# A hybrid decoder layer on eight cores: VectorE makes every low part of the weights, the softmax becomes one fused instruction per head, and GpSimd's part goes

### What is the reference?

```python
u = rms_norm(h, norm_mix_g);  proj = einsum('bsd,de->bse', u, w_in)      # 1024 -> 3*512 + 512 + 2*128
y_conv = gate_b * causal_dwconv(gate_c * hc, conv_w)                     # 3 taps, 512 channels
q = rms_norm(q per head, q_norm_g);  k = rms_norm(k per head, k_norm_g)  # 8 query heads, 2 key heads of 64
logits = einsum(q, k) * 64 ** -0.5 + bias          # window of 128, blocks of 128 queries x 256 keys
logits = where(valid, logits, -1e30)               # in the band, and key_pos >= 0
m = maximum(max(logits), sink)
p = exp(logits - m);  denom = sum(p) + exp(sink - m)
y_attn = einsum(p / denom, v)
y = concatenate([rms_norm(y_conv, g_conv), rms_norm(y_attn, g_attn)])
h = h + einsum('bse,ed->bsd', y, w_out)
u = rms_norm(h, norm_ffn_g);  up = causal_dwconv(einsum(u, w_up), ffn_conv_w) + ffn_conv_b   # 1024 -> 5632
g, val = up[..., :2816], up[..., 2816:]
h = h + einsum('bsf,fd->bsd', silu(g) * val, w_down)
```

### What does the change do?

1. **All low parts on DVE.** `rest_on_vector`, `weight_rest` and POOL's queue of subtractions are gone; `unit_rest` on DVE makes every unit's low part in one instruction, and one semaphore `w_split` counts them in order. In the first phase every unit from 3 on stands at 2u - 4.5 in the list.
2. **Softmax.** Scores stay unscaled; bias rows are stored times 8. Per head one fused instruction reads scores and bias, adds, scales by -1/8, writes the negated logits, and gives the row minimum with the negated sink as start. The sink is a 257th column of the logits (written by POOL), so ACT's row sum has it already. Exponentials use scale -1. Gone: mask (988), maximum (990), 992, 996, 1005, 712.
3. **Edge mask.** ACT adds it once to the bias of a head half, behind the exponentials of the block-1 step of that half; block 1 therefore comes before block 0 (`ATTENTION`). The halo bias is copied by ACT with the mask in it.
4. **Short convolution.** The first tap goes to ACT (`first_tap`), the other two stay on DVE as a step of their own, and the product with rstd is left out: the branch norm takes the factor out again, and its epsilon is started in the square sum from the first statistic by one ACT instruction (`y_square_sum` in `root`).
5. **Scores.** The matmuls of the two key heads (rows 0 to 63 and 64 to 127 of PE) alternate (`paired_passes`) where each head's had stood together.
6. **Bias load.** ACT issues it behind the rounding of the last x tile; SP goes from unit 4 to unit 5 directly.

```diff
-def rest_on_vector(u):
-    if u < U_UP + SLOTS - 1:
-        return u < HALVED or u in EARLY_ON_VECTOR
-    return u >= U_DOWN or u % 2 == 0
-ATTENTION = ((0, 0), (1, 0), (0, 1), None, (1, 1))
+ATTENTION = ((1, 0), (0, 0), (1, 1), None, (0, 1))
...
-    steps += [(2 * u - 4.5, "weight_rest", u) for u in range(HALVED, U_OUT + SLOTS - 1) if rest_on_vector(u)]
+    steps += [(2 * u - 4.5, "weight_rest", u) for u in range(HALVED, U_OUT + SLOTS - 1)]
...
+        steps += [(end - 1.8, "first_tap", j), (end - 1.4, "other_conv_taps", j)]
...
-            for u in range(UNITS):
-                if not rest_on_vector(u):
-                    weight_rest(pool, u, rest_by_pool, POOL_STEP)
+            for a in range(STEPS):
+                if buffer_before(a) is not None:
+                    pool.wait_ge(turned, 2 * buffer_before(a) + 2)
...
+                pool.tensor_copy(logits[:, :, logits.shape[2] - 1], neg_sinks[:, first:first + n]) \
+                    .then_inc(sink_set, 1)
...
+            def paired_passes(groups):
+                for o, hi, _, a_hi, _ in groups:
+                    pe.matmul(o, hi, a_hi, start=True, stop=False)
+                for o, hi, _, _, a_lo in groups:
+                    pe.matmul(o, hi, a_lo, start=False, stop=False)
+                for o, _, lo, a_hi, _ in groups:
+                    mm = pe.matmul(o, lo, a_hi, start=False, stop=True)
...
-                            pe.wait_ge(*rest_done(u))
+                            pe.wait_ge(w_split, u + 1)
...
+                if index == ST_MIX:
+                    act.activation(y_square_sum[:, :], psum[:, STAT_BANK, TX - T:TX], ACT.Identity,
+                                   bias=conv_eps[:, :], scale=EPS * CONV_WIDTH / P).then_inc(conv_floor_set, 1)
...
+                if data == BIAS_AFTER:
+                    act.wait_ge(rows_stored, 16)
+                    act.dma_start(bias[:, :, :], bass.AP(tensor=bias_rows.tensor, offset=0,
...
             def unit_rest(u):
-                if u < UNITS and rest_on_vector(u):
-                    weight_rest(dve, u, rest_by_vector, KD * P)
...
+                dve.wait_ge(w_hi_done, u + 1)
+                dve.tensor_tensor(w_lo[:, u % SLOTS, 0:n], w_raw[:, u % RAW_SLOTS, 0:n],
+                                  w_hi[:, u % SLOTS, 0:n].bitcast(F32), ALU.subtract).then_inc(w_split, 1)
...
+                for m in range(n):
...
+                    last = dve.tensor_tensor_reduce(logits[:, m, 0:keys], scored, added, -1.0 / SCORE_SCALE,
+                                                    neg_sinks[:, sink:sink + 1], ALU.add, ALU.min,
+                                                    neg_top[:, a, m:m + 1])
```

196 lines of the change are left out of this document (98 added, 98 removed).

### What does the profiler show before the change?

The page is one execution under the profiler, slowest core; times in us unless marked ns, Lnnn a source line. Parts: engine busy times, 40 slices in busy tenths (PEclk is TensorE's granted clock), DMA queues, the critical chain, the costliest instruction groups (busy, mean ns, idle before and its releaser), DMA issues.

```text
span 328.6 us, 6034 instructions; the slowest of 8 cores (325.3 to 328.6 us)
## 1 busy us (share of the span) xinstructions
PE 305.6 (93%) x2409; PEld 298.7 (91%) x2409; DVE 253.2 (77%) x407; ACT 181.3 (55%) x325; POOL 143.7 (44%) x107
## 2 busy tenths in 40 slices
PE   8776879998896899699999999999999999999996
PEld 6775879998796899599999999999999999999996
DVE  2890689999958689759999999999999995554520
ACT  3733766775654485376666666666666653344310
POOL 4755473363644389626556474655647000000000
PEclk9599797999999999789999999999999999999999
DMA  6987525052423325516555546455555658777400
GB/s 173 256 227 279 190 76 185 2 192 66 129 73 122 127 69 193 192 64 191 194 193 189 184 157 203 168 193 192 190 189 139 181 162 264 217 210 204 140 19 16
DMA packets 17688, 52.62 MB, mean 160 GB/s; under 512 B 1875, under 2 KB 5244, under 8 KB 17660
## 3 DMA queue, kind: packets, MB, share of 16 engines
q1 hardware_dynamic: 17644, 52.22, 50.7%
q10 hardware_dynamic: 16, 0.01, 0.0%
HBM read 51.16 MB, written 1.06 MB: 159 GB/s over the span
## 4 chain that ended last, share of the span: by engine, by line
PE 71%; DVE 21%; DMA 4%; ACT 3%; issue 1%; ACTq 0%; POOL 0%; POOLq 0%
PE psum L448 23%; PE psum L450 22%; PE psum L449 22%; DMA w_raw<-w_main 4%; DVE square_sum L873 3%; DVE u_lo L1045 3%; DVE u_lo L879 2%; DVE scratch L937 1%; PE psum L622 1%; DVE g_lo L1017 1%; DVE w_lo L853 1%; DVE w_lo L365 1%; DVE scratch L921 1%; DVE top L990 1%; PE psum L463 1%
## 5 line engine op out<-in xcount | busy, mean ns | idle before, releaser
L365 POOL TENSOR_TENSOR w_lo<-w_raw,w_hi 128x512 fp32r<-128x512 f32 x88 | 133.4, 1540 | 106.1 <-ACT w_hi L667 106.1
L448 PE MATMUL psum<-u_hi,w_hi 128*128 128x258 f32 (+2 forms) x496 | 148.2, 299 | 9.3 <-DVE scratch L904 3.9
L450 PE MATMUL psum<-u_hi,w_lo 128*128 128x258 f32 (+2 forms) x496 | 144.1, 291 | 0.0
L449 PE MATMUL psum<-u_lo,w_hi 128*128 128x258 f32 (+2 forms) x496 | 143.8, 290 | 0.0
L667 ACT ACTIVATE w_hi<-w_raw 128x1024 fp32r<-128x1024 f32 (+1 forms) x91 | 93.9, 1033 | 38.6 <-PE psum L450 24.7
L448 PEld LDWEIGHTS psum<-u_hi,w_hi 128*128 128x128 f32 x496 | 96.6, 195 | 11.8 <-DVE scratch L904 4.2
L449 PEld LDWEIGHTS psum<-u_lo,w_hi 128*128 128x128 f32 x496 | 97.1, 196 | 0.5
L450 PEld LDWEIGHTS psum<-u_hi,w_lo 128*128 128x128 f32 x496 | 96.8, 195 | 0.0
L365 DVE TENSOR_TENSOR w_lo<-w_raw,w_hi 128x1024 fp32r<-128x1024 f32 (+1 forms) x47 | 56.8, 1213 | 20.9 <-ACT w_hi L667 20.8
L448 PE MATMUL psum<-g_hi,w_hi 128*128 128x256 f32 (+1 forms) x240 | 67.7, 282 | 3.2 <-DVE g_lo L941 3.1
L450 PE MATMUL psum<-g_hi,w_lo 128*128 128x256 f32 (+1 forms) x240 | 67.2, 280 | 0.0
(11 more groups left out here) (131 smaller groups left out, 278.6 us busy)
## 6 DMA issues: line engine op xcount, KB each, us to landing
w_raw<-w_main SPq DMA_DIRECT2D x67, 512.0 KB, 3.3
w_raw<-w_down SPq DMA_DIRECT2D x16, 448.0 KB, 4.4
w_raw<-w_down SPq DMA_DIRECT2D x8, 512.0 KB, 4.4
w_raw<-w_main SPq DMA_DIRECT2D x6, 256.0 KB, 7.3
x_gains<-x SPq DMA_DIRECT2D x7, 193.0 KB, 5.9
bias<-bias_rows SPq DMA_DIRECT2D x1, 1024.0 KB, 12.5
out<-h SPq DMA_DIRECT2D x8, 128.0 KB, 4.4
x_gains<-x SPq DMA_DIRECT2D x1, 197.0 KB, 4.9
```

Of the source, the lines that this page charges most:

```text
L365: rest = engine.tensor_tensor(w_lo[:, u % SLOTS, part], w_raw[:, u % RAW_SLOTS, part], w_hi[:, u % SLOTS, part].bitcast(F32), ALU.subtract)
L448: pe.matmul(o, hi, a_hi, start=first, stop=False)
L449: pe.matmul(o, hi, a_lo, start=False, stop=False)
L450: return pe.matmul(o, lo, a_hi, start=False, stop=last)
```

### How long did it take before?

| | us |
|---|---|
| median of 2 runs | 330.67 (330.42 to 330.92) |
| the profiled execution | 330.36 |
| its span on the slowest core (core 0) | 328.6 |
| the other cores' spans | 325.3 to 327.5 |

### What happened to the run time?

New time over old: 0.970, so faster.

The changed kernel takes **320.5 us** (median, 319.64 to 322.04), the kernel before 330.72 beside it: a ratio of 0.970 with a 95% interval of 0.968 to 0.973. That is 10.2 us less. The forecast was 313.9 us with a range of 307 to 322, so the sign and the range held and the gain of 16.5 us was 6 us too large.

What follows compares the result with a forecast made beforehand. PE was taken to bound the kernel from 143 us on, so gains must come earlier, from 23.6 us of idle and half clock; 5.7 + 4.5 + 2.0 + 2.0 + 1.5 + 0.8 = 16.5 off 330.36 gave 313.9, range 307 to 322.

Steps and rivals of the forecast that it cites:

- the pauses only move: Rival: POOL's former work blocks in DVE's order, only boundary and half the start gain stay; 320 to 327 us, chance 0.10.
- Output to up-projection: 130 to 143 us: without POOL's stretch DVE keeps up and PE's pause and half clock go; gain 5.7, bounds 3 and 6.5.
- Start: 17 to 45 us: bias in ACT's queue brings unit 6 and the first root earlier; gain 4.5, from 1.0 of clock and 3.5.
- heads to first score: 45 to 55 us: stretch goes, extra units stand where DVE waited for ACT's roots; gain 2.0, bounds 0 and 3.5.
- I take unit 6 at about 27, root 3.5 us earlier: Start: value chosen between the bounds for unit 6, which came at 30.79 before, and the first root behind it.
- the bytes are the same, gain 1: Start: lower bound, the bias moves the same bytes whether issued first or not; gain 1, against 6 us from above.
- Softmax, scores, taps: 55 to 100 us: 2.0 from softmax, mask and taps, 1.5 from alternating score matmuls; 3.5 together.
- Between the norms: 100 to 115 us: stretches go but output tiles wait for units 20 and 21; gain 0.8, bounds -0.8 and 2.5.
- 39 x 0.12 = 4.7 us: Between the norms: time for PE's 39 matmuls of the four tiles after unit 21, convolution half beginning at 10.8.
- Up-projection: DVE needs 5.64 us per two tiles against PE's 5.75, so PE stays the bound; no cost and no gain.
- DVE as the bound of this stage: Rival, up-projection: DVE's pair exceeds PE's pace, 3 to 8 us back, 316 to 321 us; chance 0.12.
- the stretch as not POOL's doing: Rival: the product's low part keeps 1.5 us without POOL, up-projection pairs cost 25 us, 347 in all; chance 0.03.

Runs made afterwards that it cites:

- run 1: The kernel before with every unit's low-part subtraction on DVE and nothing else of the change: 327.48 us, ratio 0.990.
- run 2: The changed kernel with the low parts of units 22 to 29 back on POOL in two pieces each: 326.2 us.
- Runs 8 to 12: The changed kernel with the bias load on SP's queue behind unit 6, 7 or 8, or in halves behind 8 and 11: from 319.19 us (first) to 311.56 us (last).
- run 4: The changed kernel with the fused softmax instruction split into addition, maximum and a small one: 344.82 us on a lower-clocked chip, kernel before 348.84 beside it.
- run 7: The changed kernel with the attention half of the first four output tiles in two pairs, convolution statistic with the second: 318.1 us, ratio 0.960.
- run 11: The changed kernel with the attention half in pairs and the whole bias on SP's queue behind unit 8: 337.39 us, lower-clocked chip, kernel before 348.84.

### Why was the prediction right and wrong?

The measured 320.5 lies in the stated range, but 0.5 above the 308 to 320 of the forecast itself and inside the 320 to 327 of the rival "the pauses only move". Two stages missed by more than 2 us each.

*Output to up-projection, 5.7 forecast, 5.1 measured.* Right in mechanism and nearly in size; run 1 makes it alone and run 2 takes it away (4.9 us in the stage). The 0.5 us that the last stage seems to gain belong here too: in the three cores of the kernel before where the half clock behind this pause lasted only 3.4 us, that stage takes 185.4 to 185.5 us, as in the changed kernel, and in the others 186.0 to 186.3.

*Start, 4.5 forecast, and heads to first score, 2.0: together 1.8 instead of 6.5 at the first softmax.* This is the larger miss, 4.7 us, and the step that failed is "I take unit 6 at about 27, root 3.5 us earlier". It lay near the lower bound of that same term, "the bytes are the same, gain 1": unit 6 came 0.8 us earlier and the root 0.4. I had placed the value between the ends as if a second queue carried part of the load, although the DMA engines were busy for 0.94 of the stretch from 12 to 31 us. The part behind the root was nearer: 2.0 forecast, 1.4 measured up to the first softmax. Runs 8 to 12 show both halves of the mechanism: taking the bias from ahead of unit 6 does bring the root to 26 to 27 us, and it is worth little while some other unit stands behind 1 MB.

*Softmax, scores, taps: 3.5 forecast, 4.3 measured.* By PE's own marks, first score product to attention statistic, it is 5.7: 51.2 before, 45.5 changed. The low parts on DVE add nothing to that (51.1 in run 1), as I had taken it; they only put a unit ahead of DVE's attention norm. The parts of the 5.6 from run 1 to the changed kernel are: the fusion gives 2.4 (run 4), where 2.0 had been given to fusion, mask and taps together; the score order gives 1.4 by its rows, forecast 1.5 (the terms 0.11 x 5 per step were too large, 0.34 is right, but none is lost, since PE has no gap left there); some 1.8 is left, 5.6 - 2.4 - 1.4, for taps, mask, sink and their small instructions, which no run took apart. The fused instruction was taken as 0.45 and occupies 0.40. The stretch behind the first softmax in the changed kernel (core 2):

```profile
48.00:95.00 47.00, 47.00 (x401) 45.68 (x400) 39.40 (x103) 35.09 (x91) 0.50 (x3) 1.00 0.34 115
```

*Between the norms, +0.8 forecast, -1.7 measured.* DVE's timeline from the start of the attention norm in the changed kernel:

```profile
96.57 1.28 DVE L960 SCALAR_TENSOR_TENSOR scratch<-scratch,vec,rstd_attn 128x258 f32<-128x258 f32 x3
...
99.85 1.21 DVE L871 TENSOR_TENSOR w_lo<-w_raw,w_hi 128x1024 fp32r<-128x1024 f32 x1
...
101.32 1.22 DVE L871 TENSOR_TENSOR w_lo<-w_raw,w_hi 128x1024 fp32r<-128x1024 f32 x1
```

The times of the step were right: unit 20 at 4.6 behind the start of the norm (99.85 + 1.21 - 96.57 = 4.5), unit 21 at 6.1 (101.32 + 1.22 - 96.57 = 6.0), and "a new PE pause of some 3 us" (2.7 for the two units). The step that failed is "39 x 0.12 = 4.7 us": behind the pause PE ran at half clock until 108.3 us, with a product every 0.22 us instead of 0.12, so that the 39 products took 7.7 us and the convolution half began at 13.8 behind the start of the norm instead of 10.8. By run 7 the clock's share of that is 2.4 us. The same prediction charged the clock for the pause at the boundary, and left it out of a pause that it forecast itself. It had also read the stage before from core 0, which takes 13.1 us there at full clock, where the median core takes 13.6 with 3.4 us at half clock. Run 7 agrees from the other side: with shorter pauses the clock stayed at 1.00.

*Up-projection, 0 forecast.* Right; the 0.5 us belong to the boundary, as said above. A pair in the changed kernel, DVE's timeline:

```profile
170.72 1.22 DVE L871 TENSOR_TENSOR w_lo<-w_raw,w_hi 128x1024 fp32r<-128x1024 f32 x1
...
176.12 0.41 DVE L1084 TENSOR_TENSOR g_lo<-scratch,g_hi 128x256 fp32r<-128x256 f32 x1
176.46 1.22 DVE L871 TENSOR_TENSOR w_lo<-w_raw,w_hi 128x1024 fp32r<-128x1024 f32 x1
```

5.74 us per pair, the low part at 0.41, PE without a gap. DVE as the bound of this stage fell, with the 25 us that every added unit at its full length would have cost, and so did the stretch as not POOL's doing. "The pauses only move" was the rival with most truth in it: it named the wait between the norms, and the start indeed kept its pause.

### What carries over to other kernels?

A transfer that was moved to another queue freed little here (0.8 us at unit 6), because the DMA engines were busy for 0.94 of that stretch; ask how many bytes stand ahead of the next load that someone waits for, and cut the large one that isn't needed yet (here two halves, each at its time, were worth more than the other edits of the start together). A wait that a change adds can have two prices, its length and the clock behind it: in run 7 PE's idle time between the norms shrank only from 3.6 to 3.2 us, and the clock was the larger part of what was won. And POOL's help, which stretched DVE's instructions with two SBUF inputs by 1.1 us each, cost 5 us in the stage where PE waited for DVE, and nothing where PE was the bound.

### What did the runs show that was not expected?

- The first product on rows 64 to 127 of PE starts 0.01 us after the first on rows 0 to 63 even when two others stand between them in program order (0.92 us for twelve, as with strict alternation, 0.91), but with six in a row it starts 0.35 us behind (1.25 us for twelve).
- 512 KB less ahead of one unit brought the first softmax forward by 4.9 us in the median (45.6 to 40.7), although a bias of 512 KB lands in 7.1 us and one of 1 MB in 11.5. Unit 9 is rounded 4.7 us earlier (33.9 instead of 38.6), so nearly all of it is there by then. On core 1, where PE's clock was 1.00 from 17 to 45 us in both runs, the gain is 3.5 us (44.2 to 40.7) and ACT's wait for unit 9 had been 3.42; six of the seven other cores, most of which had a lower clock in run 11, gain more (4.4 to 6.1).
- A pause of the same length is not always followed by the lower clock. In the kernel before, PE waits 2.3 us for the attention norm in all eight cores; seven then run at half clock for 3.4 us, and core 0 stays at 1.00. In run 2 one core of eight stays at 1.00 behind the 3 us at the boundary. So the price of a pause is a range, here 3 to 5 us at the boundary.
